# Compression hidden layer and branch gates with high and low operand parts in one stationary matrix

### Which function is being tuned?

```python
def compress(kraw, pe, w1, w2):
    s = kraw.shape[1]
    n_cmp = (s - CMP_BLOCK) // CMP_STRIDE + 1                 # 15 blocks
    idx = np.arange(n_cmp)[:, None] * CMP_STRIDE + np.arange(CMP_BLOCK)[None, :]
    kb = kraw[:, idx] + pe[None, None, :, None, :]            # 15 x 32 x 4 heads x 128
    hdn = jax.nn.silu(jnp.einsum("bnlhd,ldf->bnhf", kb, w1))  # 60 rows x 256
    return jnp.einsum("bnhf,fe->bnhe", hdn, w2)

h = rmsnorm(x, norm_w[layer])
proj = h @ w_in[layer]          # the last 48 columns are g_br
kc = rope(compress(heads(kc_raw, N_KV_HEADS), ...), cmp_pos)
vc = compress(heads(vc_raw, N_KV_HEADS), ...)
gates = jax.nn.sigmoid(g_br).reshape(b, s, N_KV_HEADS, GROUP, 3)
```

### Which lines change?

For the compression, the high and low parts of the 60 rows stand side by side in one stationary matrix of 120 columns, and each 256 columns of weights are multiplied twice (high and low weights) in place of three times. The result has 120 rows: 60 from the high part, 60 from the low one, each multiplied by the whole weight. The gates do the same with the 48 weight columns (96 stationary columns, high and low tokens as the moving operand). The two halves are added where the result is turned: the transpose through the identity becomes two accumulating matmuls per block, against the first and the second part of the identity. SiLU moves behind this sum, to the copy out of the turned result. The ScalarE and VectorE split instructions write strided into the new tiles `kb` and `wg`; several scratch tiles move.

```diff
-        kbf = at("kbf", SC + 8 * K, [P, CMP_BLOCK, CMP_ROWS])
-        kb_hi = at("kb_hi", SC + 16 * K, [P, CMP_BLOCK, CMP_ROWS], F32R)
-        kb_lo = at("kb_lo", R, [P, CMP_BLOCK, CMP_ROWS], F32R)
-        w2 = at("w2", SC + 8 * K, [P, 2, 2, HD])
-        gbT = at("gbT", SC, [3 * NQ, S])
+        kbf = at("kbf", R, [P, CMP_BLOCK, CMP_ROWS])
+        kb = at("kb", SC + 8 * K, [P, CMP_BLOCK, 2, CMP_ROWS], F32R)
+        wg = at("wg", SC + 1 * K, [P, KT, 2, 3 * NQ], F32R)
+        w2 = at("w2", R, [P, 2, 2, HD])
+        gbT = at("gbT", SC, [2 * 3 * NQ, S])
...
+                if k.i is None and k.base == T0["gbr"]:
+                    act.wait_ge(kb_sum, 2)
+                    act.activation(wg[:, :, 0, :], raw_gates(k), ACT.Copy).then_inc(hi_done, 1)
+                    return
...
-                act.activation(hdn[:], pair(At(G0[name]))[0:CMP_ROWS, 0, 0:CMP_H], ACT.Silu).then_inc(acc_free, 1)
+                act.activation(hdn[:], pair(At(G0[name]))[0:2 * CMP_ROWS, 0, 0:CMP_H], ACT.Copy).then_inc(acc_free, 1)
...
-                act.activation(hdnT[:, n, :, :], ps[:, 4, 0:2 * CMP_ROWS], ACT.Copy).then_inc(hdnT_ready, 1)
+                act.activation(hdnT[:, n, :, :], ps[:, 4, 0:2 * CMP_ROWS], ACT.Silu).then_inc(hdnT_ready, 1)
...
-            act.activation(kb_hi[:], kbf[:], ACT.Copy).then_inc(kb_hi_done, 1)
+            act.activation(kb[:, :, 0, :], kbf[:], ACT.Copy).then_inc(kb_hi_done, 1)
...
-            act.activation(gbT[:], pair(At(G0["gbr"]))[0:3 * NQ, 0, 0:S], ACT.Copy).then_inc(acc_free, 1)
+            act.activation(gbT[:], pair(At(G0["gbr"]))[0:6 * NQ, 0, 0:S], ACT.Copy).then_inc(acc_free, 1)
...
+            def hidden_tile(k, out, j):
+
+                pe.wait_ge(lo_done, (k + 1).n)
+                s = k.slot(RING)
+                for q in range(4):
+                    m = 4 * j + q
+                    cols = slice(q * CMP_H, (q + 1) * CMP_H)
+                    pe.matmul(out, kb[:, m], w_hi[:, s, cols], start=m == 0, stop=False)
+                    mm = pe.matmul(out, kb[:, m], w_lo[:, s, cols], start=False, stop=m == CMP_BLOCK - 1)
+                mm.then_inc(tile_used, 1)
...
-                        tile(At(T0[phase] + k), pair(At(g)), j, 8, lambda m, tb: kb_hi[:, m, :],
-                             lambda m, tb: kb_lo[:, m, :], kts=4, rows=CMP_ROWS, blocks=1, width=CMP_H)
+                        hidden_tile(At(T0[phase] + k), pair(At(g))[0:2 * CMP_ROWS, 0, 0:CMP_H], j)
...
-                    ins = pe.transpose(ps[:, 4, f * CMP_ROWS:(f + 1) * CMP_ROWS], hdn[:, f * P:(f + 1) * P],
-                                       ident[0:CMP_ROWS, 0:CMP_ROWS])
+                    for n in range(2):
+                        ins = pe.matmul(ps[:, 4, f * CMP_ROWS:(f + 1) * CMP_ROWS], hdn[:, f * P:(f + 1) * P],
+                                        ident[0:2 * CMP_ROWS, n * CMP_ROWS:(n + 1) * CMP_ROWS],
+                                        start=n == 0, stop=n == 1)
...
-                pe.matmul(gate_rows, w_hi[:, s, cols], a_hi[:, m, :], start=m == 0, stop=False)
-                pe.matmul(gate_rows, w_lo[:, s, cols], a_hi[:, m, :], start=False, stop=False)
-                mm = pe.matmul(gate_rows, w_hi[:, s, cols], a_lo[:, m, :], start=False, stop=m == KT - 1)
+                pe.matmul(gate_rows, wg[:, m], a_hi[:, m, :], start=m == 0, stop=False)
+                mm = pe.matmul(gate_rows, wg[:, m], a_lo[:, m, :], start=False, stop=m == KT - 1)
...
-                ins = pe.transpose(ps[:, 7, tb * 3 * NQ:(tb + 1) * 3 * NQ], gbT[:, tb * P:(tb + 1) * P],
-                                   ident[0:3 * NQ, 0:3 * NQ])
+                for n in range(2):
+                    ins = pe.matmul(ps[:, 7, tb * 3 * NQ:(tb + 1) * 3 * NQ], gbT[:, tb * P:(tb + 1) * P],
+                                    ident[0:6 * NQ, n * 3 * NQ:(n + 1) * 3 * NQ], start=n == 0, stop=n == 1)
```

More of the change, by code:

```diff
@@ L163, in at, with raw_gates @@
             return nc.alloc_sbuf_tensor_at(name, shape, dt, offset=base + off)
+        def raw_gates(k):
+            return raw[:, k.slot(RING), 0:KT * 3 * NQ].rearrange("p (k m) -> p k m", k=KT)
         def sem(name):
@@ L265, in build @@
         ckT = at("ckT", SC, [P, 2, NKV, S])
-        kbf = at("kbf", SC + 8 * K, [P, CMP_BLOCK, CMP_ROWS])
-        kb_hi = at("kb_hi", SC + 16 * K, [P, CMP_BLOCK, CMP_ROWS], F32R)
-        kb_lo = at("kb_lo", R, [P, CMP_BLOCK, CMP_ROWS], F32R)
-        w2 = at("w2", SC + 8 * K, [P, 2, 2, HD])
-        gbT = at("gbT", SC, [3 * NQ, S])
+        kbf = at("kbf", R, [P, CMP_BLOCK, CMP_ROWS])
[3 more added lines that the diff above has]
+        gbT = at("gbT", SC, [2 * 3 * NQ, S])
         kcr = at("kcr", SC + 10 * K, [N_CMP, NKV, HD])
         kct = at("kct", SC + 12 * K, [N_CMP, 4, NKV, HALF])
-        hdn = at("hdn", SC + 24 * K, [CMP_ROWS, CMP_H])
+        hdn = at("hdn", SC + 24 * K, [2 * CMP_ROWS, CMP_H])
         hdnT = at("hdnT", SC + 25 * K, [P, 2, 2, CMP_ROWS])
@@ L1093, in split @@
                 dve.wait_ge(hi_done, (k + 1).n)
+                if k.i is None and k.base == T0["gbr"]:
+                    dve.tensor_tensor(wg[:, :, 1, :], raw_gates(k), wg[:, :, 0, :].bitcast(F32), ALU.subtract)\
+                        .then_inc(lo_done, 1)
+                    return
                 dve.tensor_tensor(w_lo[:, k.slot(RING), :], raw[:, k.slot(RING), :],
@@ L1352, in block_lo @@
                 dve.wait_ge(kb_hi_done, n + 1)
-                dve.tensor_tensor(kb_lo[:], kbf[:], kb_hi[:].bitcast(F32), ALU.subtract).then_inc(kb_ready, 1)
+                dve.tensor_tensor(kb[:, :, 1, :], kbf[:], kb[:, :, 0, :].bitcast(F32), ALU.subtract).then_inc(kb_ready, 1)
             steps(At(T0["kcvc"] + T_K), 2)
@@ L2174, in _ @@
             pe.wait_ge(lo_done, T0["gbr"] + 1)
-            gate_rows = pair(At(G0["gbr"]))[0:3 * NQ, 0, 0:S]
-            s = T0["gbr"] % RING
+            gate_rows = pair(At(G0["gbr"]))[0:6 * NQ, 0, 0:S]
             for m in range(KT):
-                cols = slice(m * 3 * NQ, (m + 1) * 3 * NQ)
-                pe.matmul(gate_rows, w_hi[:, s, cols], a_hi[:, m, :], start=m == 0, stop=False)
-                pe.matmul(gate_rows, w_lo[:, s, cols], a_hi[:, m, :], start=False, stop=False)
-                mm = pe.matmul(gate_rows, w_hi[:, s, cols], a_lo[:, m, :], start=False, stop=m == KT - 1)
+                pe.matmul(gate_rows, wg[:, m], a_hi[:, m, :], start=m == 0, stop=False)
+                mm = pe.matmul(gate_rows, wg[:, m], a_lo[:, m, :], start=False, stop=m == KT - 1)
             mm.then_inc(tile_used, 1)
```

### What did one profiled run look like?

One profiled execution on the slowest core, in us unless ns is written; L12 is line 12 of the kernel. 1 busy time (PEld: TensorE's weight loads), 2 busy tenths in 40 slices (PEclk: granted clock), 3 DMA queues, 4 the chain that ended last, 5 costly groups with the idle time before them and its releaser, 6 DMA issues.

```text
span 2268.6 us, 31288 instructions
## 1 busy us (share of the span) xinstructions
PE 2255.1 (99%) x10413; PEld 1867.9 (82%) x10413; DVE 1554.2 (69%) x1938; ACT 1106.3 (49%) x1439; POOL 148.7 (7%) x283
## 2 busy tenths in 40 slices
PE   9999999999999999999999999999999999999998
PEld 8888888888888888888888888888888888888886
DVE  6676777777775555888777776666655666665566
ACT  6455445566664444533366554445444443444444
POOL 1000110000000000011011210000000000000000
PEclk9999999999999999999999999999999999999999
DMA  8788896555565766697588887666666666666554
GB/s 307 271 286 287 313 338 242 204 208 198 205 234 173 282 221 213 205 334 272 195 292 306 302 301 250 242 202 219 218 211 218 229 225 230 224 217 207 204 208 145
DMA packets 150602, 546.52 MB, mean 241 GB/s; under 512 B 17265, under 2 KB 18032, under 8 KB 148992
## 3 DMA queue, kind: packets, MB, share of 16 engines
q1 hardware_dynamic: 112416, 405.92, 51.3%
q0 software_dynamic: 34688, 129.64, 16.7%
q10 hardware_dynamic: 3424, 9.96, 1.1%
HBM read 534.92 MB, written 10.53 MB: 240 GB/s over the span
## 4 chain that ended last, share of the span: by engine, by line
PE 94%; DVE 3%; DMA 2%; ACT 1%; issue 0%; POOL 0%; DVEq 0%; SPq 0%; ACTq 0%
PE ps L1862 23%; PE ps L1864 23%; PE ps L1863 23%; PE ps L1981 6%; PE ps L1983 5%; PE ps L1982 5%; PE ps L1901 3%; PE ps L2087 1%; DMA ada<-wa_dram 1%; PE ps L2036 1%; DVE w_lo L1094 1%; DMA raw<-ws_dram 1%; PE ps L1877 1%; PE ps L1879 1%; PE ps L1878 1%
## 5 line engine op out<-in xcount | busy, mean ns | idle before, releaser
L1094 DVE TENSOR_TENSOR w_lo<-raw,w_hi 128x1024 fp32r<-128x1024 f32 x758 | 923.6, 1224 | 596.0 <-ACT w_hi L630 580.7
L630 ACT ACTIVATE w_hi<-raw 128x1024 fp32r<-128x1024 f32 x750 | 792.5, 1061 | 999.1 <-PE ps L1864 847.2
L1862 PE MATMUL ps<-w_hi,a_hi 128*128 128x512 f32 x1612 | 629.9, 391 | 0.0
L1864 PE MATMUL ps<-w_hi,a_lo 128*128 128x512 f32 x1612 | 627.5, 389 | 0.0
L1863 PE MATMUL ps<-w_lo,a_hi 128*128 128x512 f32 x1612 | 627.3, 389 | 0.0
L1864 PEld LDWEIGHTS ps<-w_hi,a_lo 128*128 128x128 f32 x1612 | 302.6, 188 | 63.3
L1862 PEld LDWEIGHTS ps<-w_hi,a_hi 128*128 128x128 f32 x1612 | 302.7, 188 | 62.1 <-DVE a_lo L1312 0.3
L1863 PEld LDWEIGHTS ps<-w_lo,a_hi 128*128 128x128 f32 x1612 | 302.7, 188 | 61.7
L1981 PE MATMUL ps<-w_hi,a_hi 128*128 128x512 f32 x640 | 258.6, 404 | 0.6 <-DVE w_lo L1094 0.6
L1983 PE MATMUL ps<-w_hi,a_lo 128*128 128x512 f32 x640 | 249.9, 390 | 0.0
L1982 PE MATMUL ps<-w_lo,a_hi 128*128 128x512 f32 x640 | 249.4, 390 | 0.0
(11 more groups left out here) (322 smaller groups left out, 2180.1 us busy)
## 6 DMA issues: line engine op xcount, KB each, us to landing
raw<-ws_dram SPq DMA_DIRECT2D x768, 512.0 KB, 4.2
ada<-wa_dram POOLq DMA_DIRECT2D x192, 512.0 KB, 5.0
gates_spill<-gst ACTq DMA_DIRECT2D x16, 512.0 KB, 6.0
ga<-gates_spill POOLq DMA_DIRECT2D x8, 512.0 KB, 4.3
gb<-gates_spill POOLq DMA_DIRECT2D x8, 512.0 KB, 5.6
bias_c<-b_merge_dram POOLq DMA_DIRECT2D x9, 256.0 KB, 4.9
cb<-c_dram POOLq DMA_DIRECT2D x2, 1024.0 KB, 6.3
x<-x_dram POOLq DMA_DIRECT2D x2, 1024.0 KB, 8.5
```

The costliest lines, as they stand in the source:

```text
L630: act.activation(w_hi[:, k.slot(RING), :], raw[:, k.slot(RING), :], ACT.Copy).then_inc(hi_done, 1)
L1094: dve.tensor_tensor(w_lo[:, k.slot(RING), :], raw[:, k.slot(RING), :], w_hi[:, k.slot(RING), :].bitcast(F32), ALU.subtract).then_inc(lo_do ...
L1862: pe.matmul(o, hi(m, tb), w_hi[:, s, cols], start=m == 0, stop=False)
L1864: mm = pe.matmul(o, lo(m, tb), w_hi[:, s, cols], start=False, stop=m == of * kts - 1)
```

### How long did it take before?

| | before |
|---|---|
| median of 3 runs | 2270.15 us (2268.53 to 2270.98) |
| profiled execution, its own time | 2270.24 us |
| span in the profile | 2268.6 us |
| TensorE (PE) busy | 2255.1 us, 99% |
| weight loads (PEld) busy | 1867.9 us, 82% |
| VectorE (DVE) busy | 1554.2 us, 69% |
| ScalarE (ACT) busy | 1106.3 us, 49% |
| granted TensorE clock | 0.999 of full speed |

### Faster or slower?

Change in run time: -0.17%.

The changed kernel took 2266.15 us (median of 14 runs, 2263.98 to 2267.72) against 2269.78 us before (14 runs, 2267.71 to 2272.66): ratio 0.9983, 95% interval 0.9976 to 0.9990, 3.6 us less. That is a change of under 0.2%, and the time lies above the forecast range of 2260.0 to 2265.2 us. The profiled execution took 2264.54 us with a span of 2262.9 us, which is 5.7 us less than the profiled execution before; both lie within the scatter of their kernels.

The account below looks back on a forecast made before the run. The prediction took TensorE to bound the kernel (94% of the chain of waits): -9.3 us of matmuls, +0.7 for turnings, +0.5 for weight supply, -8.1 us in sum, so 2262.0 us, range 2260.0 to 2265.2.

Parts of the forecast that it names:

- the turnings: Transposes of compression and gate results: from 6 to 12 small matmuls, 0.7 us more likely, at most 1 us.
- TensorE bounds the stretch: Compression and gates: TensorE without gaps, a third of the matmuls goes, saving 7.5 us and 1.85 us, together 9.3 us.
- A weight load of 120 columns hides behind a matmul of 256 columns: Compression and gates: a 128-column load takes 0.12 us, so it fits behind a 0.117 us matmul or costs a few ns.
- The rival: Compression and gates: loads do not hide, 160 matmuls take about 0.19 us each, time 2273 us; chance of slower 0.02.
- Supply is half a microsecond short in each stretch: Compression: weight tiles arrive every 1.87 us against 1.84 needed, half a microsecond short over sixteen tiles; 0.5 us taken off.
- the four-slot ring: Compression weight tiles: their four buffer slots should mostly hold the half microsecond of short supply in each stretch.
- No wait but that for weights: Compression stretches: only weight supply was counted as a possible wait of TensorE, at 0.5 us; no accumulator wait was named.

### Why was the prediction wrong?

The forecast was 2262.0 us, 8.1 us less than before; 3.6 us less was measured, outside the range. The main cause: the shorter compression work let TensorE run ahead of its weights and, at one place, of the emptying of an accumulator. It waited some 3.1 us for weights in the second compression stretch and 0.6 us for an accumulator in the first, and its ordinary matmuls were a little slower: 4.2 us by the account of the trace (3.5 of waits at compression tiles and 0.7 at ordinary ones), where the forecast had set 0.5 us. A further 1.1 us went to the turnings, at 1.8 us in place of 0.7. With the third matmul put back, in the new form, the waits fell to 0.08 us and the kernel took 2271.37 us, 1.0004 of the time before.

- *TensorE bounds the stretch, and a third of the compression and gate matmuls goes: 7.5 + 1.85 us.* Right. Without the waits the compression fell from 22.58 to 15.11 us and the gates from 5.55 to 3.76.
- *A weight load of 120 columns hides behind a matmul of 256 columns.* Right. The loads take 182 ns in their records, yet the matmuls start 0.117 to 0.119 us apart. The Trainium skill, page "TensorE: Matmul & The Clock Gate", section "LDWEIGHTS (loading the stationary operand)", gives columns / 1.2 ns for a load, so an estimate of 100 ns for 120 columns. The record is 82 ns longer than that, but it grows with the columns as the page says: 162 ns at 96 columns, 182 at 120. The rival, loads in the open and 2273 us, did not happen.
- *The turnings cost 0.7 us more, at most 1.* Mis-sized: 1.8 us (0.77 to 2.55). The forecast counted 12 small matmuls for 6. Here an fp32 matmul stands in the trace as two records and a transpose as one, so it was 24 for 6, most of them 0.11 us apart.
- *Supply is half a microsecond short in each stretch and the four-slot ring mostly holds it.* This step failed. The forecast read a tile rate (1.87 us a tile) from a stretch where TensorE itself set the pace, and took it for what the supply can do. The row it read spans eight issues and so seven distances: less 0.33 us for the last issue that is 2.1 us a tile, which is TensorE's own pace before (2.07). What held TensorE up is the round of a slot: landing, ScalarE's copy, VectorE's low part, then the next issue. Round the longest wait it took 8.9 us, 6.4 of them for the landing, where four tiles at 1.84 us would allow 7.4.
- *Why only the second stretch is short of weights.* Two things take up the slack there. With the transfers of the modulation weights cut to an eighth (so that the modulation is computed from incomplete data) the waits of that stretch fell from 3.1 to 0.5 us and the kernel took 2263.07 us. With ScalarE's gate step (two sigmoids behind a table load of 1.28 us) moved behind the stretch they fell to 1.3 us and it took 2263.72 us. The same move in the kernel before left it at 2269.40 us, no change that can be told from zero. Both intervals against the time before (0.9949 to 0.9977 and 0.9957 to 0.9981) touch that of the change (0.9976 to 0.9990), so the sizes rest on the traces more than on these ratios. The times themselves agree: the five runs with less modulation traffic (2261.45 to 2263.96 us) all lie below the fourteen of the change (2263.98 to 2267.72), and the six with the gate step late (2262.84 to 2264.87) overlap with them a little. By which way the gate step lengthens the waits stays open.
- *No wait but that for weights.* The 0.6 us in the first stretch is another wait, which the forecast put at nothing: an ordinary tile needs its accumulator, which ScalarE has not yet emptied. On TensorE's timeline of the changed kernel:

```profile
125.90 0.28 PE L2160 MATMUL ps<-w_lo,kb 128*120 128x256 f32 x1
126.64 0.50 PE L1873 MATMUL ps<-w_hi,a_hi 128*128 128x512 f32 x1 [0.46 <-ACT proj L876]
```

Two compression tiles ahead of that tile had been 2.8 us of cover for the evictions and were now 1.9; the second eviction ended 2.5 us after the stretch began in both kernels.

### What carries over to other kernels?

Before shortening the work of a bounding engine, follow the round of one buffer slot (landing, each engine that must read it with what else stands in that engine's order, reissue), divide by the slots, and compare that with the new pace; a rate read where the engine was the bound does not tell what the supply can do. If the margin is thin, look at what stands in the order of the splitting engine at the start of that stretch, and move what is not needed there. Look also at what the cut work had covered, such as the emptying of an accumulator. And where a transpose gives way to an fp32 matmul, count the records: here it was two for each matmul and one for each transpose.

### What was not expected of the hardware?

Two halves placed side by side in the stationary matrix are nearly free on the loading side: 120 columns in place of 60 moved the spacing of matmuls with 256 columns from 0.117 to 0.117 to 0.119 us, and 96 in place of 48 from 0.113 to 0.118.

How long a weight transfer of 512 KB took went with how close it was issued to others. In the changed kernel those issued some 4 us or more behind the one before, at 187.69, 198.24 and 209.39 us, landed in 3.3, 4.3 and 3.2 us; the four issued within 3.6 us from 189.97 on landed in 6.2 us in the median. Over the whole of 181 to 216 us the DMA engines still moved no more than before, by the windows view (TensorE, weight loads, VectorE, ScalarE, GpSimd busy; clock; DMA share; GB/s), before, after and then with the gate step late:

```profile
181.00:216.00 35.00, 35.00 (x202) 30.24 (x201) 24.16 (x27) 21.18 (x23) 2.65 (x5) 1.00 0.84 294
```

```profile
181.00:216.00 35.00, 32.58 (x175) 27.45 (x174) 23.24 (x24) 19.82 (x22) 2.11 (x4) 1.00 0.81 285
```

```profile
181.00:216.00 35.00, 34.13 (x183) 29.12 (x182) 23.44 (x25) 18.94 (x20) 2.12 (x4) 1.00 0.83 301
```

TensorE waited for weights at 285 GB/s, and the same transfers in another order came at 301: on the average of the stretch the DMA engines were not at their limit while it waited. Within the groups of transfers it is not shown.
